# Seven chunks of the samples' keys are multiplied and summed beside the first chunk's projections

## The diff under test

The list entry that starts the first pair's gathers moves ahead of the first chunk's projections, and the projections are given out 16 units at a time, with one key chunk after each portion: 112 units make seven chunks. The attention slots then begin with key chunk 7, and all later work of the samples comes seven slots earlier: the first pair's keys end at slot 56, the second pair's at slot 127, and 23 `V` of the second pair lie within the attention, 9 after it.

```diff
         rot[0], rot[1] = [5, 6, 7], 0
         fill += proj(0)
-        give(10 ** 6, False)
         emit("K0", 0)
+        while fill:
+            give(16, False)
+            emit(*dec.pop(0))
         NG = NCH // 2
```

## The computation

```python
# prompt: h = rms_norm(x); q, k, v, gates = h @ w_in; causal stick-breaking
# attention; gated merge with a short convolution; w_o; residual; SwiGLU
# samples: one new token each, 8192 past tokens in pages of the cache
k_past = cache_k[l][page_table].reshape(n_dec, -1, SB_HEADS, HEAD_DIM)
v_past = cache_v[l][page_table].reshape(n_dec, -1, SB_HEADS, HEAD_DIM)
k_all = jnp.concatenate([k_past, k], axis=1)
v_all = jnp.concatenate([v_past, v], axis=1)
o_att = stick_breaking(q, k_all, v_all, sb_bias[l], past + jnp.arange(t_dec), 0)

def stick_breaking(q, k, v, bias, q_pos, k_lo):
    z = einsum('bqhd,bkhd->bhqk', q, k) * HEAD_DIM ** -0.5 + bias
    log_1m = where(mask, log_sigmoid(-z), 0.0)
    suffix = cumsum(log_1m, reverse=True) - log_1m
    w = where(mask, exp(log_sigmoid(z) + suffix), 0.0)
    return einsum('bhqk,bkhd->bqhd', w, v)
```

## Baseline

| | us |
|---|---|
| time, median of 3 runs (1711.73 to 1712.31) | 1712.28 |
| profiled execution, its own time | 1701.46 |
| span of its slowest core (the others from 1681.6) | 1699.8 |
| TensorE matmul busy (PE) | 1391.7 (82%) |
| VectorE busy (DVE) | 936.9 (55%) |
| ScalarE busy (ACT) | 700.2 (41%) |
| GpSimd busy (POOL) | 668.5 (39%) |
| time of the packets on the software DMA queue, share of 16 engines | 47.4% |

### Its profile

How to read it: one execution, slowest core, us unless ns; L and a number is a source line. 1 busy time by engine, 2 the same in 40 slices (tenths; PEclk the granted TensorE clock), 3 DMA queues, 4 the chain that set the end, 5 groups by cost and what they waited for, 6 DMA issues and landing times.

```text
span 1699.8 us, 22970 instructions; the slowest of 8 cores (1681.6 to 1699.8 us)
## 1 busy us (share of the span) xinstructions
PE 1391.7 (82%) x6723; PEld 562.2 (33%) x6852; DVE 936.9 (55%) x1521; ACT 700.2 (41%) x852; POOL 668.5 (39%) x540
## 2 busy tenths in 40 slices
PE   4989887877578688879666786688968799999998
PEld 2444332222122222323212231343423344444443
DVE  5755999987578797877534473432312244222122
ACT  3321656665476676766534462321101222211111
POOL 1001888885527677785745405121333100000000
PEclk9999999998798899989879797799979999999999
DMA  9522545447435565667788948945899844444121
GB/s 217 118 89 88 162 136 162 149 149 163 135 60 157 137 204 175 167 162 221 154 134 141 154 102 148 224 80 101 194 169 168 132 136 133 100 75 75 26 99 63
DMA packets 70316, 231.88 MB, mean 136 GB/s; under 512 B 8806, under 2 KB 9062, under 8 KB 65846
## 3 DMA queue, kind: packets, MB, share of 16 engines
q0 software_dynamic: 49104, 164.35, 47.4%
q1 hardware_dynamic: 21094, 66.07, 11.6%
HBM read 299.14 MB, written 28.45 MB: 193 GB/s over the span
## 4 chain that ended last, share of the span: by engine, by line
PE 53%; DMA 14%; DVE 13%; issue 10%; ACT 5%; POOL 2%; SPq 1%; DVEq 0%; ACTq 0%; POOLq 0%
PE ps L875 16%; PE ps L880 9%; PE ps L853 5%; DMA arena<-cache_v,arena 5%; PE ps L828 4%; DVE arena L1146 3%; DMA arena<-w_gu 3%; PE ps L948 3%; DMA arena<-cache_k,arena 2%; DVE arena L1148 2%; PE ps L856 2%; PE ps L972 2%; PE ps L913 2%; PE ps L814 2%; PE ps L936 2%
## 5 line engine op out<-in xcount | busy, mean ns | idle before, releaser
L1471 POOL TENSOR_TENSOR arena<-arena 128x1024 f32<-128x1024 f32 x128 | 302.5, 2363 | 138.9 <-DVE arena L1156 88.9
L875 PE MATMUL ps<-arena 128*128 128x512 bf16 (+1 forms) x1722 | 320.9, 340 | 15.4 <-DMA arena<-w_gu 13.4
L1041 ACT ACTIVATE arena<-ps,arena 128x1024 bf16<-128x1024 f32 (+1 forms) x160 | 164.3, 1027 | 234.2 <-PE ps L949 209.1
L853 PE MATMUL ps<-arena 128*128 128x512 bf16 x749 | 214.5, 434 | 25.2 <-DMA arena<-w_m 17.3
L1413 POOL DMA_INDIRECT arena<-cache_v,arena x128 | 123.7, 967 | 225.4 <-PE ps L840 139.2
L875 PEld LDWEIGHTS ps<-arena 128*128 128x128 bf16 x1760 | 147.2, 98 | 184.6 <-issue 25.5
L1015 ACT ACTIVATE arena<-ps,arena 128x1024 f32<-128x1024 f32 (+1 forms) x160 | 164.3, 1027 | 103.0 <-PE ps L917 51.6
L1349 DVE TENSOR_TENSOR arena<-ps,arena 128x512 bf16<-128x512 f32 (+1 forms) x110 | 62.6, 584 | 260.8 <-PE ps L875 249.7
L1113 ACT ACTIVATE arena<-ps 128x512 f32<-128x512 f32 (+1 forms) x110 | 56.3, 512 | 312.8 <-PE ps L875 309.9
L1163 DVE TENSOR_REDUCE arena<-arena 128x16 f32<-128x1024 f32 x128 | 155.4, 1214 | 23.2 <-POOL arena L1471 23.1
L880 PE MATMUL ps<-arena 128*128 128x512 bf16 (+1 forms) x732 | 162.2, 379 | 0.9 <-issue 0.2
(11 more groups left out here) (142 smaller groups left out, 1611.4 us busy)
## 6 DMA issues: line engine op xcount, KB each, us to landing
arena<-w_m POOLq DMA_DIRECT2D x32, 768.0 KB
arena<-w_gu POOLq DMA_DIRECT2D x22, 1024.0 KB
arena<-x SPq DMA_DIRECT2D x32, 512.0 KB, 11.1
arena<-x1s SPq DMA_DIRECT2D x32, 512.0 KB, 6.9
x1s<-arena SPq DMA_DIRECT2D x16, 512.0 KB, 4.0
y<-arena SPq DMA_DIRECT2D x16, 512.0 KB, 3.0
arena<-w_d POOLq DMA_DIRECT2D x22, 256.0 KB
kp<-arena SPq DMA_DIRECT2D x16, 256.0 KB
```

The source lines that it names most:

```text
L853: return pe.matmul(out, w[:, off + n, :], rhs[:, n, :], start=st, stop=sp_)
L875: return pe.matmul(out[:, 0:nn], w[:, 0 if kd == "fg" else 1, n, (f % 2) * 128:(f % 2) * 128 + 128], h2[:, n, c0:c0 + nn], start=st, stop=sp_)
L1041: act.activation(w_t[s % 2][:, :, cols(s):512], pz(s)[:, :, cols(s):512], AF.Exp, bias=sbb[:, h:h + 1]).then_inc(wt_made, 1)
L1471: pool.tensor_tensor(k3, k3, qb_t.unsqueeze(1).broadcast_to([128, TK, 512]), ALU.mult).then_inc(k_multiplied, 1)
```

## Forecast, written ahead of the run

It took GpSimd to bound the first projections, and DMA the first pair's value slots and, at share 1.03, the gate-up blocks. Terms 8 + 7 - 27 = -12 us gave 1700 us, range 1683 to 1724.

## On the chip

Slower: a run takes 1.1% more time than it did.

The changed kernel takes 1731.62 us (median of four runs, 1729.23 to 1733.41) against 1712.01 us for the kernel before in the same runs: ratio 1.0107, 95% interval 1.0082 to 1.0133. It is slower by 18 to 20 us, about 1%; 12 us less were predicted.

The account below looks back on a forecast made before the run.

Parts of the forecast that it names:

- First projections, 8 us lost: First chunk's projections: GpSimd needs about 4.6 us per 16 units, TensorE about 3.5, drains wait too; 8 us lost.
- Seven key slots that become value slots, 34 us given back for them: Attention: seven key slots become slots of two value products; key slots ran at 4.8 us each, 34 us for seven.
- Attention's end, 5 to 10 us lost: Second pair's value slots at 6 to 7 us each: 42 to 49 us in for 34, less some merge weights moving out.
- the 7 in the sum: Attention's term in the forecast sum, 7 us lost, from the range of 5 to 10 us.
- Gate-up blocks, 25 to 30 us back: Gate-up blocks after the merge: fourteen of fifteen value products leave DMA-full stretches where TensorE stood idle; 25 to 30 us back.
- The slower case that was named: Added value slots at 8.6 us (26 us lost), w_d and w_gu hold back half the gate-up gain: about 1730 us; slower 0.27.
- the 27 us: Gate-up blocks' term in the forecast sum, 27 us gained, from the range of 25 to 30 us.

## Afterwards

### Why the prediction was wrong

Main cause: the change moves all later work of the samples seven attention slots ahead. That brings 14 value products, each of two gathered value chunks and two products to a slot, out of the feed-forward into the end of the attention, where they cost more than their going gave back: slots 128 to 163 grew by 39.9 us, the gate-up blocks of the feed-forward shrank by 31.5. With that shift alone (the last seven key chunks of the first pair of samples left out, the first projections untouched) the kernel took 1725.02 us, 1.0086 times the kernel before (1.0058 to 1.0114), of a whole loss of 1.0107. With the changed kernel held to one value product to a slot for the second pair of samples the time was 1715.40 us, 1.0014 times (0.9987 to 1.0041). On top of the shift comes the later start of the attention, 7.8 us, which was foreseen.

**First projections, 8 us lost: right.** 22.8 us became 30.6. The prediction set 4.6 us of GpSimd's work for every 16 units against 3.5 us of TensorE's (its 23 us over seven portions are 3.3). VectorE sums in list order and waits for GpSimd, and the drains behind the sum hold TensorE. With the seven multiplications cut to 8 of 512 columns the stretch took 24.8 us.

**Seven key slots that become value slots, 34 us given back for them: right.** These slots had taken 36.1 us with a key chunk each (slots 128 to 135). The chunk was no part of that price: with the keys early and seven slots left without the samples' work the kernel still took 1721.58 us, 1.0060 times the kernel before (1.0035 to 1.0084), and the seven empty slots took 50.5 us against 49.9 with a chunk in each. So taking chunks out of the attention bought nothing for the late start, and the prediction had put no gain on it.

**Attention's end, 5 to 10 us lost: this is the step that failed.** Slots 128 to 163 grew from 247.1 to 287.0 us, by 40. That is 33 us more than the 7 in the sum, and the whole miss (1731.62 less 1700) is 32. Two sizes were off:

- Seven added slots of two value products were put at 6 to 7 us each, as an estimate that the second pair meets fewer weights. Slots 152 to 159 took 62.9 us, 9.0 each. No row had shown 6 to 7; in the kernel before, the last four slots, which hold the second pair's first products, took 31.8 us, 8.0 each. Four value chunks are about 7 us of all 16 DMA engines (in 94 us of the changed kernel the packets of 43.9 value chunks took 0.81 of these engines' time: 1.73 us each), and the DMA share in these slots was 0.95.
- The first pair's values and the second pair's soft steps were to lose some weights and get shorter. The same 24 slots' work took 193.8 us (slots 128 to 152) where it had taken 178.2 (135 to 159). The seven slots of the soft steps are half of it, 40.8 us against 33.4: before, they met the output products of the merge that is woven into the slots, at a granted clock of 0.95 on core 2; now they meet the merge's gate and projection products and two transfers of merge weights, at 0.83. That these neighbours are the cause was not tried.

The rest of the 40 us follows: 62.9 and 15.6 in, 36.1 out, 1.0 less in the last four slots, a difference of 41.4 between medians taken one by one.

**Gate-up blocks, 25 to 30 us back: right.** They gave 31.5 us, 137.4 to 105.9. It is less than what moved: 28 chunks of 1.73 us are 48 us of the DMA engines. The blocks could give back little more, because of the 106 us TensorE is busy for 99.83. So DMA work left a stretch in which matmuls covered part of it for one in which they cover less, TensorE busy 63.47 of 94 us at a granted clock of 0.79.

**The slower case that was named** (value slots at 8.6 us, 26 us lost instead of 7, and half of the 27 us held back, 1730 us) came near in time by luck and was half right in mechanism: the slots were that slow, at 9.0 us, but the attention's end lost 40 us and not 26, and nothing was held back, 31.5 us and not 13. The two misses cancel.

**How far the DMA engines alone set these slots.** With the second pair's gathers at half their bytes, slots 152 to 163 fell from 94.1 to 82.6 us and the time to 1716.18 us, 1.0028 times the kernel before (1.0007 to 1.0049). On core 2 TensorE's waits for values fell from 16.0 to 6.1 us, its waits for the drain of a merge's product rose from 8.7 to 14.0, and its busy time for the same products fell from 65.23 to 54.96 us as the granted clock rose from 0.79 to 0.89. The two limits lie close together. At one product to a slot (59.4 us for these slots, 5.4 each) the DMA share was no lower, 0.96 on core 2, but TensorE waited 5.1 us for values and was busy for 47.37 of 60.1 us.

The Trainium skill, in "DMA: Bandwidth & Descriptors", section "Anatomy of one DMA — SWDGE (gpsimd) path", gives a DMA 2.0 us and its bytes at 436 KB to a microsecond; for the 512 KB that a gather reads by the program the moving part would be an estimate of 1.2 us. The trace has 1.73 us of all engines to a gather, with eight cores at work, and the measurement decides.

What stays open: the shift alone (0.86%) and the late start alone (0.60%) add up to more than the whole (1.07%), within their intervals, so the split between the two is known only roughly. Open too is the source of 4.6 us in slots 57 to 99, which the shift alone shows as well (229.5 against 225.2 us). And the waits for the merge's drain are explained only by the program, in which two value products take two of three accumulator banks.

### What to carry to other kernels

Before work is pulled forward in a list, price what its successors do in the slots that they then reach: here seven light chunks moved out cost 8 us, and what moved up behind them filled the DMA engines. A transfer that is half hidden by matmuls is worth leaving there; a stretch that it leaves gives back only down to its next limit. One value product to a slot was nearly hidden (5.4 us a slot), two were not (9.0). And look for a neighbour in the trace that already runs the new mix: the last four slots showed 8 us each.

### What the runs showed of the hardware

Halving a value gather's bytes took its load on the DMA engines to 57%: in 60 us of the run with the second pair's gathers at half their bytes, the packets of 33.0 gathers took 0.99 us of all 16 engines each, against 1.73. The granted clock fell with TensorE's idle time: 0.79 in the slots of two value products (63.47 of 94 us busy), 0.97 in the gate-up blocks (99.83 of 106), where it had been 0.90 before, with 108.08 of 136 us busy; its two levels are 1.2 and 2.4 GHz. What the lower level costs in those slots shows in the same 254 products: 65.23 us busy at 0.79, 54.96 at 0.89 with the gathers halved.
